# SSD chunk states computed for two x tiles at once from high and low parts, with C's convolution in front of the angles

## The edit

- The states are computed for two tiles of x at once: B's tokens and the decayed x tokens are split into high and low parts (`btok_h`, `btok_l`, `xw_h`, `xw_l`), and each of 7 chunks takes three fp32r matmuls of 256 columns. There are four such blocks in place of eight. ScalarE writes the high parts, GpSimd the low parts, but for the last tile, where VectorE does.
- GpSimd's low parts of the tokens stand in its order by tile (`tokens_at`). The low parts of the latent keys, which stood there, come behind the split of the first four blocks of the output weights, and their high parts on ScalarE behind the absorbed queries.
- The last turn of the keys, `turn_keys(3)`, comes after the second turn of the queries. The inside part of the SSD output comes in front of the last states.
- The convolution of C stands in front of the reduction of the rotary angles on VectorE, and on ScalarE C's copies and activations, the sine and the table load for exp and ln stand earlier.
- `mask` and `xo` change places in memory, and their loads wait accordingly.

```diff
         assert e2 <= e
+        (xw_h, btok_h), e2 = at(where["ckh"], [("xw_h", [P, 2, PRIOR, P], F32R), ("btok_h", [P, PRIOR, 2 * P], F32R)])
+        assert e2 <= where["kth"]
+        (xw_l,), _ = at(where["xw"], [("xw_l", [P, 2, PRIOR, P], F32R)])
+        (btok_l,), _ = at(where["btok"], [("btok_l", [P, PRIOR, 2 * P], F32R)])
...
             sp.wait_ge(misc_evac, M_CK[3] + 1)
-            sp.wait_ge(ck_split, 4)
...
             sp.dma_start(wv[:], wv_in).then_inc(wv_in_s, 16)
-            sp.wait_ge(st_ready, CH)
+            sp.wait_ge(st_ready, CH // 2)
...
             sp.dma_start(lnb[:], long_in[2].partition_broadcast(P)).then_inc(lnb_in, 16)
-            sp.wait_ge(w_used, used(WO0 - 1))
+            sp.wait_ge(ck_split, 4)
...
                 pool.tensor_tensor(lo, raw_of(b), hi.bitcast(F32), ALU.subtract).then_inc(w_split, 1)
-            keys_at = {AT_X[j, 1] + 1: j - 3 for j in range(3, 7)}
+            def tokens_of_b_low(g):
+                pool.wait_ge(bt_hi, g + 1)
+                c = slice(g * P, (g + 1) * P)
+                pool.tensor_tensor(btok_l[:, :, c], btok[:, 0:PRIOR, c], btok_h[:, :, c].bitcast(F32), ALU.subtract).then_inc(bt_split, 1)
+
+            def tokens_low(j):
+                pool.wait_ge(xw_hi, j + 1)
+                pool.tensor_tensor(xw_l[:, j % 2], xw[:, j % 2], xw_h[:, j % 2].bitcast(F32), ALU.subtract).then_inc(xw_split, 1)
+
+            tokens_at = {AT_X[3, 0] + 3: 0, AT_X[3, 0] + 5: 1}
+            tokens_at.update({AT_X[j + 1, 1] + NSPLIT + 1 - j % 2: j for j in range(2, 7)})
...
                                    ALU.add).then_inc(own_ready, 1)
-            for m in range(NC, len(MID)):
+            for m in range(NC, WO0 - MID0):
+                if m in tokens_at:
+                    tokens_low(tokens_at[m])
                 low(MID0 + m)
-                if m in keys_at:
-
-                    r = keys_at[m]
-                    pool.wait_ge(ck_hi, 1)
-                    c = slice(2 * r, 2 * r + 2)
-                    pool.tensor_tensor(ckl[:, c, :], kvs[:, c, 0:KVLAT], ckh[:, c, :].bitcast(F32), ALU.subtract).then_inc(ck_split, 1)
-            for b in range(QB0, NBLK):
+                if m == NC:
+                    tokens_of_b_low(0)
+                    tokens_of_b_low(1)
+            for i in range(4):
+                low(WO0 + i)
+            pool.wait_ge(ck_hi, 1)
+            for r in range(4):
+                c = slice(2 * r, 2 * r + 2)
+                pool.tensor_tensor(ckl[:, c, :], kvs[:, c, 0:KVLAT], ckh[:, c, :].bitcast(F32), ALU.subtract).then_inc(ck_split, 1)
+            for b in range(WO0 + 4, NBLK):
...
                         mm.then_inc(tr_ready, 1)
-            def states(j):
-
-                pe.wait_ge(tr_evac, 2 * j + 2)
-                if j == 0:
+            def states(i):
+
+                if i < 3:
+                    pe.wait_ge(xw_split, 2 * i + 2)
+                else:
+                    pe.wait_ge(xw_split, 2 * i + 1)
+                    pe.wait_ge(xw_last, 1)
+                if i == 0:
                     pe.wait_ge(btr_evac, 4)
-                if j >= 1:
-                    pe.wait_ge(st_evac, j)
-                g = j // 4
+                if i % 2 == 0:
+                    pe.wait_ge(bt_split, i // 2 + 1)
+                if 1 <= i < 3:
+                    pe.wait_ge(st_evac, i)
+                if i == 3:
+
+                    pe.wait_ge(tr_evac, 2 * CH)
+                    pe.wait_ge(xs_copied, CH)
+                g = slice(i // 2 * P, (i // 2 + 1) * P)
+                dst = bk(4)[:, 0:2 * P] if i == 3 else bk(7)[:, i % 2 * 2 * P:(i % 2 + 1) * 2 * P]
+                dst = dst.rearrange("p (j d) -> p j d", j=2)
                 for c in range(PRIOR):
-                    mm = pe.matmul(bk(7)[:, (j % 4) * P:(j % 4 + 1) * P], btok[:, c, g * P:(g + 1) * P], xw[:, j % 2, c, :],
-                                   start=c == 0, stop=c == PRIOR - 1)
+                    mm = three(dst, btok_h[:, c, g], btok_l[:, c, g], xw_h[:, :, c, :], xw_l[:, :, c, :], c == 0, c == PRIOR - 1)
...
             gaps = {NC + 2: [lambda: turn_x(0)], AT_X[2, 1]: [decays], AT_X[2, 1] + 2: [cb], AT_X[2, 1] + 3: [lambda: turn_x(1)],
-                    AT_X[3, 0]: [lambda: states(0), lambda: segments(0)],
-                    AT_X[3, 1]: [lambda: states(1), lambda: segments(1), lambda: turn_x(2)],
-                    AT_X[4, 0]: [lambda: states(2)], AT_X[4, 1]: [lambda: segments(2), lambda: turn_x(3)],
-                    AT_X[5, 0]: [lambda: states(3), lambda: turn_rope_keys(0)], AT_X[5, 1]: [lambda: segments(3), lambda: turn_x(4)],
-                    AT_X[6, 0]: [lambda: states(4), lambda: turn_rope_keys(1)], AT_X[6, 1]: [turn_query_latent, lambda: turn_x(5)],
-                    AT_X[7, 0]: [lambda: states(5), lambda: turn_keys(0)],
+                    AT_X[3, 0]: [lambda: segments(0)],
+                    AT_X[3, 1]: [lambda: states(0), lambda: segments(1), lambda: turn_x(2)],
+                    AT_X[4, 1]: [lambda: segments(2), lambda: turn_x(3)],
+                    AT_X[5, 0]: [lambda: states(1), lambda: turn_rope_keys(0)], AT_X[5, 1]: [lambda: segments(3), lambda: turn_x(4)],
+                    AT_X[6, 0]: [lambda: turn_rope_keys(1)], AT_X[6, 1]: [turn_query_latent, lambda: turn_x(5)],
+                    AT_X[7, 0]: [lambda: states(2), lambda: turn_keys(0)],
...
                     pe.wait_ge(xs_copied, CH)
-                    pe.wait_ge(st_evac, CH)
+                    pe.wait_ge(st_evac, 3)
...
             def ssm_before(g):
+                pe.wait_ge(st_evac, 4)
...
                 mm.then_inc(qa_ready, 1)
-            states(6)
...
             query(QB0 + 2, 2, 2)
-            turn_keys(3)
...
             turn_query(False, 1)
+            turn_keys(3)
             turn_x(7)
-            ssm_inside(0)
             absorb(1)
-            states(7)
...
             turn_query(True, 1)
+            ssm_inside(0)
             ssm_inside(1)
+            states(3)
...
             silu(2)
+            for g in range(2):
+                c = slice(g * P, (g + 1) * P)
+                act.wait_ge(btr_evac, 2 * g + 2)
+                act.activation(btok_h[:, :, c], btok[:, 0:PRIOR, c], ACT.Copy).then_inc(bt_hi, 1)
+            kv_squares(3)
+            c_copy(0)
+            silu(3)
+            kv_squares(4)
+            c_silu_of(0)
+            c_copy(1)
+            high(MID0 + NSPLIT)
+            high(MID0 + NSPLIT + 1)
+            c_silu_of(1)
+            high(MID0 + NSPLIT + 2)
+            high(MID0 + NSPLIT + 3)
+            kv_squares(5)
...
             act.activation(cs[:], cs[:], ACT.Sin).then_inc(cs_ready, 1)
-            kv_squares(3)
-            silu(3)
-            for c in range(4, 6):
-                kv_squares(c)
-            high(MID0 + NSPLIT)
-            high(MID0 + NSPLIT + 1)
-            c_copy(0)
             kv_squares(6)
-            high(MID0 + NSPLIT + 2)
-            high(MID0 + NSPLIT + 3)
-            c_copy(1)
-            c_silu_of(0)
-            c_silu_of(1)
             act.preload_act_table_set("natural_log_exp_and_others")
-            high(MID0 + NSPLIT + 4)
-            kv_squares(7)
...
             act.activation(dte[:], dte[:], ACT.Ln, bias=1.0).then_inc(dt_log, 1)
+            high(MID0 + NSPLIT + 4)
+            kv_squares(7)
...
                 act.activation(xs[:, j * P:(j + 1) * P], bk(x_bank(j) + 1)[:, 3 * P:4 * P], ACT.Copy).then_inc(xs_copied, 1)
-            def keep_state(j):
-                act.wait_ge(st_ready, j + 1)
-                act.activation(state[:, j * P:(j + 1) * P], bk(7)[:, (j % 4) * P:(j % 4 + 1) * P], ACT.Copy).then_inc(st_evac, 1)
+            def keep_state(i):
+                act.wait_ge(st_ready, i + 1)
+                src = bk(4)[:, 0:2 * P] if i == 3 else bk(7)[:, i % 2 * 2 * P:(i % 2 + 1) * 2 * P]
+                act.activation(state[:, 2 * i * P:2 * (i + 1) * P], src, ACT.Copy).then_inc(st_evac, 1)
+
+            def tokens_high(j):
+                act.wait_ge(tr_evac, 2 * j + 2)
+                act.activation(xw_h[:, j % 2], xw[:, j % 2], ACT.Copy).then_inc(xw_hi, 1)
...
                 act.wait_ge(ck_ready, 1)
+                act.wait_ge(st_ready, CH // 2)
...
             after(AT_X[2, 1], last_tap, 4)
+            before(AT_X[3, 0] - 2, tokens_high, 0)
             before(AT_X[3, 0] - 2, own_x, 1)
-            before(AT_X[3, 0], keep_state, 0)
+            before(AT_X[3, 0], tokens_high, 1)
...
             before(AT_X[3, 0], silu, 4)
-            before(AT_X[3, 0], latent_keys_high)
-            after(AT_X[3, 1], keep_state, 1)
+            after(AT_X[3, 1], keep_state, 0)
+            for j in (3, 5):
+                before(AT_X[j + 1, 1], tokens_high, j)
...
                 after(AT_X[j + 1, 1], last_tap, 3 + j)
-                after(AT_X[j + 2, 0], keep_state, j)
+                if j % 2:
+                    after(AT_X[j + 2, 0], keep_state, j // 2)
```

(33 more changed lines are left out.)

## The computation

```python
xbc = silu(causal_depthwise_conv(xbc_raw, conv_w, conv_b))   # x (1024), B (256), C (256)
dt = softplus(dt_raw + dt_bias);  a = -exp(a_log)
# per chunk of 128 tokens, A = dt*a, X = x*dt
a_cum = cumsum(A, axis=2)
y_diag = einsum('bclsgr,bcsgrp->bclgrp', cb[..., None] * decay, X)
decay_to_end = exp(a_cum[:, :, -1:] - a_cum)
states = einsum('bclgn,bclgr,bclgrp->bcgrpn', Bc, decay_to_end, X)
# running state: hc * chunk_decay + states
y_off = einsum('bclgn,bcgrpn,bclgr->bclgrp', Cc, prev, exp(a_cum))
...
kv = rms_norm(c_kv) @ w_kvb          # latent keys, absorbed into the query here
out = layer_norm(ALPHA * x + gate * (concat([o_attn, o_ssm]) @ w_out))
```

## The kernel as it stood

| | |
|---|---|
| time, median of 3 runs | 329.96 us (329.29 to 330.71) |
| the profiled execution's own time | 330.54 us |
| its span (slowest core) | 328.8 us; the cores 326.8 to 328.8 us |
| TensorE busy | 316.0 us, 96% |
| VectorE, ScalarE, GpSimd busy | 228.5 us (69%), 156.2 us (48%), 127.4 us (39%) |
| TensorE busy from 118 to 124 us | 5.05 of 6 us |
| TensorE busy from 130 to 220 us | 89.89 of 90 us; VectorE 52.95, ScalarE 45.48, GpSimd 58.27 us |
| TensorE's wait in front of `segments(0)`, and in front of `turn_keys(3)` | 0.22 us, 0.55 us |
| one weight block's low part on GpSimd (128x512) | 1.29 us |
| granted TensorE clock, mean by core | 0.991 to 0.994 |

### Profiler output for the unedited kernel

How to read it: one execution, slowest core, us unless ns; L and a number is a source line. 1 busy time by engine, 2 the same in 40 slices (tenths; PEclk the granted TensorE clock), 3 DMA queues, 4 the chain that set the end, 5 groups by cost and what they waited for, 6 DMA issues and landing times.

```text
span 328.8 us, 4683 instructions; the slowest of 8 cores (326.8 to 328.8 us)
## 1 busy us (share of the span) xinstructions
PE 316.0 (96%) x1750; PEld 272.9 (83%) x1750; DVE 228.5 (69%) x353; ACT 156.2 (48%) x271; POOL 127.4 (39%) x105
## 2 busy tenths in 40 slices
PE   8999899999999989999999999999999999999990
PEld 5977677999998878888888888889788989898970
DVE  0798898999677999886525532697795454465966
ACT  3242334752336456253486445473555272665740
POOL 1000001301057595477776565811510360738610
PEclk9999999999999999999999999999999999999996
DMA  6999997010534633455535444447399180658301
GB/s 181 325 330 308 342 320 254 4 57 2 128 106 101 186 92 103 101 132 153 131 100 130 122 129 128 113 144 258 71 263 331 57 256 16 160 186 235 125 0 64
DMA packets 21944, 51.32 MB, mean 156 GB/s; under 512 B 2465, under 2 KB 3873, under 8 KB 21666
## 3 DMA queue, kind: packets, MB, share of 16 engines
q1 hardware_dynamic: 20194, 44.91, 47.1%
q10 hardware_dynamic: 1728, 6.12, 6.1%
HBM read 50.50 MB, written 0.52 MB: 155 GB/s over the span
## 4 chain that ended last, share of the span: by engine, by line
PE 74%; DVE 12%; DMA 9%; ACT 2%; SPq 1%; issue 1%; DVEq 0%; ACTq 0%
PE banks L510 17%; PE banks L512 17%; PE banks L511 17%; DMA xin<-xt 9%; PE banks L679 3%; PE banks L545 3%; PE banks L551 2%; PE banks L552 2%; PE banks L844 2%; PE banks L665 2%; DVE cx L1395 1%; PE banks L785 1%; DVE bct L1421 1%; PE banks L763 1%; PE banks L821 1%; PE banks L820 1%
## 5 line engine op out<-in xcount | busy, mean ns | idle before, releaser
L485 POOL TENSOR_TENSOR wl<-raw,wh 128x512 fp32r<-128x512 f32 (+1 forms) x50 | 65.5, 1326 | 95.6 <-ACT wh L946 95.6
L946 ACT ACTIVATE wh<-raw 128x512 fp32r<-128x512 f32 (+1 forms) x60 | 35.2, 616 | 55.3 <-PE banks L512 27.9
L485 POOL TENSOR_TENSOR wl<-spare,wh 128x512 fp32r<-128x512 f32 (+1 forms) x25 | 33.8, 1365 | 37.5 <-ACT wh L946 37.5
L510 PE MATMUL banks<-uh,wh 128*128 128x512 f32 x96 | 38.4, 400 | 0.8 <-ACT xs L1071 0.7
L512 PE MATMUL banks<-uh,wl 128*128 128x512 f32 x96 | 37.5, 390 | 0.0
L511 PE MATMUL banks<-ul,wh 128*128 128x512 f32 x96 | 37.4, 390 | 0.0
L1395 DVE SCALAR_TENSOR_TENSOR cx<-banks,colv_sb,cx 128x1023 f32<-128x1023 f32 (+2 forms) x21 | 26.9, 1282 | 0.7
L1304 DVE CUSTOM_DVE_ANT_0 wada<-wada,crow,colv_sb 128x1024 f32<-128x1024 f32 x16 | 19.9, 1282 | 9.7 <-DMA wada<-w_ada_rows 4.9
L551 PE MATMUL banks<-ul,wh 128*128 128x512 f32 x64 | 24.9, 389 | 0.0
L552 PE MATMUL banks<-uh,wl 128*128 128x512 f32 x64 | 24.9, 389 | 0.0
L493 POOL TENSOR_TENSOR u_own<-uh,ul 128x528 f32<-128x528 f32 x2 | 3.9, 1986 | 54.0 <-DVE ul L1348 54.0
(11 more groups left out here) (264 smaller groups left out, 802.5 us busy)
## 6 DMA issues: line engine op xcount, KB each, us to landing
wada<-w_ada_rows SPq DMA_DIRECT2D x7, 1024.0 KB, 15.4
raw<-w_z SPq DMA_DIRECT2D x18, 256.0 KB, 2.9
raw<-w_out SPq DMA_DIRECT2D x16, 256.0 KB, 4.2
more<-w_out SPq DMA_DIRECT2D x16, 256.0 KB, 4.3
wgate<-w_gate ACTq DMA_DIRECT2D x8, 512.0 KB, 5.5
xin<-xt SPq DMA_DIRECT2D x7, 512.0 KB, 15.6
spare<-w_z SPq DMA_DIRECT2D x14, 256.0 KB, 2.7
raw<-w_xbc SPq DMA_DIRECT2D x9, 256.0 KB, 3.6
```

Of the source, the lines that this page charges most:

```text
L485: pool.tensor_tensor(lo, raw_of(b), hi.bitcast(F32), ALU.subtract).then_inc(w_split, 1)
L510: pe.matmul(dst, ah, bh, start=start, stop=False)
L946: act.activation(split_to(b)[0], raw_of(b), ACT.Copy).then_inc(w_hi, 1)
```

## On the chip

Change in run time: +4.5%.

The changed kernel takes 344.78 us (median of 5 runs, 343.45 to 345.87), the kernel before 329.56 us beside it: 4.5% slower, ratio 1.0453 (95% interval 1.0432 to 1.0473). Forecast were 325.8 us.

What follows compares the result with a forecast made beforehand. VectorE's chain was taken to bound 91.7 to 120.2 us, then TensorE's own work. Gains of 2.6, 1.9 and 0.55 us, summed as 5.0 us, less 0.8 us for new work, gave 325.8 us, range 323.8 to 328.4.

Steps and rivals of the forecast that it cites:

- the price of GpSimd's and ScalarE's new work: ScalarE's token copies (about 1 us each), GpSimd's differences (about 2.3 us each) and one more VectorE difference: 0.8 us taken off.
- a gain of 5.0 us: Sum of 2.6 us up to x tile 3, 1.9 us at the states and 0.55 us at the last keys' turn.
- from x tile 3 on TensorE is busy without a gap: After a 0.73 us wait for VectorE before x tile 3, only TensorE's own work counts.
- delay weight splits: In GpSimd's queue, the new token differences make weight splits later; counted within the 0.8 us taken off.
- The front gain of 2.6 us: Up to x tile 3: dt about 3.5 us earlier; TensorE saves waits of 0.7 and 0.22 us and a 1.72 us states block.
- The states, 1.9 us: Behind x tile 3: seven states blocks of 1.72 us (12.0 us) become four new ones, 10.1 us; 1.9 us gained.
- The keys later, 0.55 us: At the last turn of the keys: turning them later takes away their wait of 0.55 us.
- The strongest rival: GpSimd makes TensorE wait a microsecond or more at six tile pairs, latent keys' low parts late: about 332 us; slower 0.03.

## Review

### Why the prediction was wrong

The prediction was 325.8 us, 1.1% faster; measured were 344.78 us, 4.5% slower. It failed mainly at one term, the price of GpSimd's and ScalarE's new work, taken as 0.8 us off a gain of 5.0 us. It held that from x tile 3 on TensorE is busy without a gap, so that only its own work counts. That was so before the change and not after it.

**The main cause.** The states' matmuls in high and low parts need differences that GpSimd makes, 2.1 us for each tile's tokens, and the low parts of the latent keys moved on GpSimd to where VectorE runs the root of the SSD norm. TensorE then has to wait where it did not before, mainly 2.34 us at a copy of a key tile, 1.82 us at the second pair of states and 3.06 us at the turned probabilities, and its granted clock is at half for some microseconds behind each wait. With these differences cut to one column, and every order kept, the kernel took 332.1 us in place of 344.8, beside 330.2 us for the kernel before: GpSimd's time carries nearly all of the loss. In that run the products lack the low parts; the shapes of TensorE's matmuls are the same.

**How GpSimd's time reached TensorE.** The prediction looked at GpSimd's own queue ("delay weight splits"). That was the smaller part: TensorE waited 0.28 us for a weight split. What hurt were three chains that end in TensorE.

- At the copy of a key tile: C's convolutions stand in front of that copy on VectorE. One operation on 3 columns among them took 1.63 us and not 0.23, until GpSimd had made the low part of B's tokens (timelines of VectorE and GpSimd, after, and of VectorE with the differences cut to one column):

```profile
83.43 1.63 DVE L1465 TENSOR_SCALAR xrc<-xrc,colv_sb 128x3 f32<-128x3 f32 x1 [1.58 <-ACT xrc L1046]
82.91 2.13 POOL L496 TENSOR_TENSOR btok_l<-btok,btok_h 128x896 fp32r<-128x896 f32 x1 [3.50 <-ACT btok_h L1074]
...
83.65 0.23 DVE L1465 TENSOR_SCALAR xrc<-xrc,colv_sb 128x3 f32<-128x3 f32 x1 [1.58 <-ACT xrc L1046]
```

  TensorE's wait at the copy was 2.34 us, and 0.96 us with the differences cut to one column, so by these two traces 1.4 us of it are GpSimd's and the rest is the order. The clock stayed at 1.00 behind the shorter one.
- At the turned probabilities: four operations on two columns took 1.05, 1.20, 1.22 and 1.21 us and not 0.17 us each, while GpSimd worked on the latent keys. With GpSimd made to wait until that root was done they were back at 0.17 us, the wait went, and the kernel took 339.1 us. This one place cost about 5.7 us.
- At the second pair of states: a root with seven stretched operations stood in front of tile 3's weighted tokens on VectorE. In the kernel before, three of its operations were stretched, and no copy by ScalarE (0.95 us) and no difference by GpSimd (2.1 us) stood between those tokens and TensorE. With that root moved behind the tokens the kernel took 341.8 us, about 3 us less, although the root was still stretched. With the differences cut to one column five of the root's operations still took over 1.2 us, beside the weight splits, and the wait was gone too. So here the order and the longer chain count as much as the stretching.

The stretching was in the trace of before, in the root of the keys' norm: operations on 8 columns took 0.17 us up to 105.2 us and about 1.2 us behind that, while GpSimd was at work (timelines of VectorE and GpSimd, before).

```profile
105.00 0.17 DVE L1375 TENSOR_SCALAR mx<-ss 128x8 int32<-128x8 int32 x1
106.38 1.18 DVE L1378 SCALAR_TENSOR_TENSOR mx<-rr 128x8 f32<-128x8 f32 x1
...
105.00 2.54 POOL L485 TENSOR_TENSOR wl<-spare,wh 128x512 fp32r<-128x512 f32 x2 [0.44 <-ACT wh L946]
```

The prediction did not use it. The Trainium skill, page "SBUF — State Buffer", section "Who interferes with whom", says that a VectorE instruction with two inputs from SBUF contends with a GpSimd instruction that reads SBUF, and that whichever comes first keeps the shared ports for its whole length. The trace agrees: the stretched times of 1.20 to 1.22 us lie just under the 1.26 to 1.28 us of one GpSimd instruction of 512 columns, and the operation of 1.63 us ended at 85.06 us, the low part of B's tokens at 85.04.

**The clock.** The prediction counted a wait at its own length. A wait of 1.82 us or more was followed by a granted clock of 0.50, the lower of TensorE's two levels (1.2 GHz in place of 2.4), and matmuls of 512 columns then cost 0.43 us and not 0.23. In the kernel before, seven more root steps (4.1 us on VectorE, nothing on GpSimd) made TensorE wait 2.74 and 0.67 us, and the stage grew by 5.6 us: some 2.2 us of it were the clock. In the changed kernel the wait of 3.06 us sits in a stage that is 6.2 us longer; 2.0 us of that are matmuls at the low clock. The Trainium skill, page "TensorE: Matmul & The Clock Gate", section "HAM oscillation — how this bites in real kernels", tells of waits behind which the array goes on at the low clock; these traces agree.

**The front gain of 2.6 us.** The prediction had dt come 3.5 us earlier, with C's convolutions and the table load ahead of it, so that VectorE no longer holds x tile 3. Counted from the first turn of B's tokens dt came at 29.9 us and not earlier than before (29.5), and x tile 3 began 0.8 us later. The cause lies in the wait of 2.34 us: with the low clock behind it (about 1.5 us) TensorE ended the last key tile so late that the last copy, dt and the decays came late as well. With GpSimd's differences cut to one column dt came 2.0 us and x tile 3 2.1 us earlier than before, so most of this gain was there to be had. What kept dt from coming earlier still was the table load for exp and ln, which waits for the sine, which waits for the angles that now stand behind C's convolutions. Moving the copies forward took the wait at the copy away and gained nothing (345.7 us): TensorE then waited 1.97 and 0.73 us in front of x tile 3. VectorE's chain set the pace there, with dt as late as before and with five stretched operations of the root of the keys' norm, which held the decays back by 4.3 us.

**The states, 1.9 us.** The forecast set seven old blocks at 1.72 us, 12.0 us, against four new ones of 21 matmuls at 0.12 us, 10.1 us. The new price was right: a block took 2.51 to 2.62 us where the clock was full. The old price was too high. 1.72 us is the time for which the 14 instructions are busy, with the end of the last one; what follows starts 1.48 to 1.56 us after the block does (timeline of TensorE, before):

```profile
127.78 1.72 PE L679 MATMUL banks<-xw,btok 128*128 128x128 f32 x14
129.26 0.48 PE L629 MATMUL banks<-gd_h,ones 128*128 128x512 f32 x1
```

The seven blocks cost 10.7 us by these distances, and the gain is an estimated 0.6 us. Any wait in front of a pair takes it away: the first pair waited 0.99 us, the second 1.82 us. From the turn of x tile 4 to the third turn of the keys, without waits for such parts, the time was 44.34 us against 44.28 us, where one pair of 2.5 us in place of two blocks of 1.56 us should have given 0.6 us. With GpSimd's differences cut to one column it was 43.86 us, so most of that was there.

**The keys later, 0.55 us.** The last turn of the keys was moved behind a turn of the query to save its wait. That wait went, but others of 0.92, 0.33 and 0.48 us for ScalarE's and VectorE's copies of the query came, and the stage grew by 1.5 us. The prediction did not look at what the removed jobs had covered: the two states blocks that stood there had given ScalarE time to take out the query. This reading was not tried by itself; in the kernel with one column in place of GpSimd's differences these waits stayed (0.9, 0.5 and 0.4 us), with one of 1.1 us for a load, and that stage was 2.5 us longer than before the change. By the stages this is where that kernel, 2.3 us ahead until then, loses its gain.

**The other side.** The strongest rival was told as GpSimd making TensorE wait a microsecond or more at each of six tile pairs (there are four), at 332 us and with 0.03 for slower. The engine was right, the size was not: it counted GpSimd's queue alone, without the slow operations of VectorE and the clock.

**What stays open.** With both of these edits together, GpSimd held back until the SSD norm's root is done and the query's root behind the tokens, the kernel took 338.0 us beside 331.1 us. The remaining 7 us were not taken apart by further runs; the trace puts waits of 2.3 us at the key copy, with the clock at half behind it, 0.9 us at the first pair, 0.9, 0.5 and 0.4 us at the query and two of 0.7 us at the scores and probabilities into them. How much of the loss is stretching and how much is GpSimd's own 2.1 us was shown by a run for the turned probabilities alone; for the key copy the traces give it, for the second pair of states it is open.

### What to carry to other kernels

An engine at 39% busy is not free to take work: ask what runs beside it, what shares its ports, and which chain of small operations ends in the engine that sets the time. Before work moves to GpSimd, look on VectorE's timeline for instructions of a few columns that take over 1 us, and count how many of them the new work will meet. Price a new wait of TensorE of about 2 us or more at 1.6 to 2 times its length, as here. Take what a block of matmuls costs from its start to the start of what follows, not from its busy time. And when a job is taken out of TensorE's order, name the wait that it had covered.

### What the runs showed of the hardware

- VectorE operations on 1 to 8 columns took 0.15 to 0.23 us while GpSimd was idle. Beside GpSimd's differences of two SBUF tiles many of them took 0.8 to 1.3 us, one 1.63 us and one 2.05 us. The three `tensor_scalar` operations at the head of a root, with one SBUF tile as input, were stretched on 2 columns (1.05, 1.20 and 1.22 us) and not on 1 column (0.14, 0.15 and 0.15 us, with GpSimd at work beside them).
- TensorE's granted clock stayed at 1.00 behind waits of 0.73, 0.92, 0.96 and 0.99 us, and fell to 0.50 behind waits of 1.82, 1.97 and 0.73, 2.34, 2.74 and 3.06 us.
- Fourteen float32 matmul instructions of 128x128 were busy for 1.72 us, and what followed started 1.48 to 1.56 us after the first of them.
